# Conditioning of layers 0 and 1 from layer 0's output weights on: blocks of 512 columns in place of groups of 256

**Profiler page.** One profiled execution on the slowest core, in us unless ns is written; L12 is line 12 of the kernel. 1 busy time (PEld: TensorE's weight loads), 2 busy tenths in 40 slices (PEclk: granted clock), 3 DMA queues, 4 the chain that ended last, 5 costly groups with the idle time before them and its releaser, 6 DMA issues.

```text
span 2701.2 us, 54007 instructions
## 1 busy us (share of the span) xinstructions
PE 2604.7 (96%) x22084; PEld 2440.2 (90%) x22084; DVE 1566.8 (58%) x2436; ACT 995.1 (37%) x1119; POOL 137.6 (5%) x178
## 2 busy tenths in 40 slices
PE   7899999999999999999999999999999999999998
PEld 3678788889999999999999999989999999999998
DVE  4464444465445445545556987877764565554654
ACT  2233233332322232222344555545533333333333
POOL 1000151100000000000020001010000000000000
PEclk9999999999999999999999999999999999999999
DMA  9898879889999999999755455455455556555653
GB/s 357 328 290 247 283 241 294 277 267 293 293 299 291 290 298 293 293 291 301 249 174 171 141 164 168 156 165 166 148 184 173 185 172 184 174 184 173 183 174 110
DMA packets 569500, 616.15 MB, mean 228 GB/s; under 512 B 10431, under 2 KB 543133, under 8 KB 568833
## 3 DMA queue, kind: packets, MB, share of 16 engines
q1 hardware_dynamic: 562674, 591.70, 68.9%
q0 software_dynamic: 6720, 22.96, 2.6%
HBM read 602.77 MB, written 13.26 MB: 228 GB/s over the span
## 4 chain that ended last, share of the span: by engine, by line
PE 85%; DVE 5%; DMA 4%; ACT 3%; issue 1%; DVEq 0%; POOL 0%; SPq 0%; ACTq 0%; POOLq 0%
PE ps L809 24%; PE ps L810 24%; PE ps L811 23%; PE pm L862 6%; DMA wide<-in_w_ada 2%; ACT w_hi L1388 2%; DVE w_lo L1866 2%; PE pm L1045 1%; PE pm L897 1%; DMA out_new_hgrn_sample<-st 1%; PE pm L883 1%; DVE h_lo L2043 1%; DVE xa L2038 0%; DMA araw<-in_w_ada 0%; PE pm L1124 0%
## 5 line engine op out<-in xcount | busy, mean ns | idle before, releaser
L1866 DVE TENSOR_TENSOR w_lo<-raw,w_hi 128x1024 fp32r<-128x1024 f32 x720 | 889.7, 1236 | 927.0 <-ACT w_hi L1388 926.3
L1388 ACT ACTIVATE w_hi<-raw 128x1024 fp32r<-128x1024 f32 x720 | 761.3, 1059 | 1261.0 <-PE ps L811 1250.4
L809 PE MATMUL ps<-h_hi,w_hi 128*128 128x264 f32 x3712 | 1085.3, 292 | 15.9 <-DVE h_lo L2043 9.1
L810 PE MATMUL ps<-h_lo,w_hi 128*128 128x264 f32 x3712 | 1065.7, 287 | 0.0
L811 PE MATMUL ps<-h_hi,w_lo 128*128 128x264 f32 x3712 | 1062.8, 286 | 0.0
L809 PEld LDWEIGHTS ps<-h_hi,w_hi 128*128 128x128 f32 x3712 | 707.5, 191 | 46.9 <-issue 42.4
L810 PEld LDWEIGHTS ps<-h_lo,w_hi 128*128 128x128 f32 x3712 | 706.4, 190 | 0.7
L811 PEld LDWEIGHTS ps<-h_hi,w_lo 128*128 128x128 f32 x3712 | 706.0, 190 | 0.0
L809 PE MATMUL ps<-f_hi,w_hi 128*128 128x264 f32 x2048 | 587.8, 287 | 0.0
L810 PE MATMUL ps<-f_lo,w_hi 128*128 128x264 f32 x2048 | 584.7, 285 | 0.0
L811 PE MATMUL ps<-f_hi,w_lo 128*128 128x264 f32 x2048 | 583.2, 285 | 0.0
(11 more groups left out here) (329 smaller groups left out, 1577.2 us busy)
## 6 DMA issues: line engine op xcount, KB each, us to landing
araw<-in_w_ada SPq DMA_DIRECT2D x152, 1024.0 KB, 9.5
raw<-in_mlp_w_up SPq DMA_DIRECT2D x128, 1024.0 KB, 5.9
raw<-in_mlp_w_down SPq DMA_DIRECT2D x128, 1024.0 KB, 5.4
raw<-in_od_w_in SPq DMA_DIRECT2D x48, 1024.0 KB, 5.3
wide<-in_w_ada SPq DMA_DIRECT2D x32, 1024.0 KB, 10.9
raw<-in_ev_w_in SPq DMA_DIRECT2D x32, 1024.0 KB, 7.1
raw<-in_ev_w_out SPq DMA_DIRECT2D x16, 1024.0 KB, 6.0
raw<-in_od_w_out SPq DMA_DIRECT2D x16, 1024.0 KB, 5.4
```

What stands on the lines that cost most here:

```text
L809: nc.tensor.matmul(acc, w_hi[:, slot, cols], xh[:, k, :], start=(k == UK * ends[0]), stop=False)
L810: nc.tensor.matmul(acc, w_hi[:, slot, cols], xl[:, k, :], start=False, stop=False)
L1388: nc.scalar.activation(w_hi[:, u, :], raw[:, p, u, :], ACT.Copy).then_inc(hi_ready, 1)
L1866: nc.vector.tensor_tensor(w_lo[:, p, u, :], raw[:, p, u, :], w_hi[:, u, :].bitcast(F32), ALU.subtract).then_inc(lo_ready, 1)
```

**Timings so far.**

| what | value |
|---|---|
| time, median of 3 runs | 2698.51 us (2696.43 to 2698.6) |
| the profiled execution | 2702.98 us, span 2701.2 us |
| TensorE busy | 2604.7 us, 96% of the span |
| VectorE / ScalarE busy | 1566.8 us (58%) / 995.1 us (37%) |
| chain that ended last | PE 85%, DVE 5%, DMA 4%, ACT 3%; L862 (conditioning groups) 6%, L883 (wide blocks) 1% |
| L862, araw, 128x256 | 2432 records, 149.0 us busy |
| DMA landing, median of a 1 MB load | araw 9.5 us, wide 10.9 us, raw from `mlp_w_up` 5.9 us |
| 700 to 840, 840 to 980, 980 to 1120, 1120 to 1260 us | PE busy 138.47, 138.65, 138.62, 138.73 of 140 us; DMA share 0.94, 0.92, 0.93, 0.93; granted clock 1.00 |

**Reference program.**

```python
D_MODEL = 2048; SEQ = 256; DEC_BATCH = 8; D_FF = 4 * D_MODEL
...
def trunk(x, c, pos0, st_gla, st_pool, st_hgrn, st_conv, p):
    c_act = jax.nn.silu(c)
    for l in range(DEPTH):                       # DEPTH = 2
        mod = (c_act @ p['w_ada'][l] + p['b_ada'][l])[:, None, :]
        sh1, sc1, g1, sh2, sc2, g2 = split_cols(mod, [D_MODEL] * 6)
        h = rms_norm(x, p['norm_mix'][l]) * (1.0 + sc1) + sh1
        y = even_mixer(h, ...) if l % 2 == 0 else odd_mixer(h, ...)   # input weights, recurrence, output weights
        x = x + g1 * y
        h = rms_norm(x, p['norm_mlp'][l]) * (1.0 + sc2) + sh2
        x = x + g2 * sq_relu_mlp(h, p['mlp_w_up'][l], p['mlp_w_down'][l])
    return rms_norm(x, p['norm_final']), ...
```

**Modification.** From `out0` on the conditioning goes in blocks of 512 columns. A block stands in the odd one of two weight groups, after its second unit, and is turned back by four transposes after the third. It is loaded as four 1 MB chunks of 512 rows x 512 columns, each buffer refilled when its chunk of the block before has been multiplied; SyncE issues chunks 0 and 1 ahead of the second half of the odd group, chunk 2 behind it, and chunk 3 between the halves of the next even group. In the MLP chunks 2 and 3 lie in another place than in `out0`. The wait of layer 1 for its conditioning is moved to the new semaphore, and its conv weights are turned in another PSUM bank.

```diff
 WIDE = 512
 QUARTERS = D // WIDE
 WIDES = 2 * QUARTERS
+WIDE_MLP0 = WIDES + (ADA_MLP0 - ADA_OUT0) // 2
+WIDE_LAYER1 = WIDE_MLP0 + 4
+WIDE_ALL = WIDES + (ADA_ALL - ADA_OUT0) // 2
 def ada_cols(a):
         araw_more = [at(f"araw_more{i}", [P, KT // 2, GC], F32, o) for i, o in enumerate((o_z + 24 * T * 4, o_mw))]
         x_rows = at("x_rows", [P, NCH, D], F32, o_h)
...
-            def phase(count, g, view, col, k0=0, rates=None):
-                for i in range(2):
-                    group(g + i, i, view, col(i), k0)
-                    if rates:
-                        ada_group(rates[0] + i, *rates[1](i))
-                with sp.Fori(0, count // 2 - 1) as j:
-                    for p in range(2):
-                        i = 2 * j + (2 + p)
-                        group(g + i, p, view, col(i), k0)
-                        if rates:
-                            ada_group(rates[0] + i, *rates[1](i))
+            def late_chunk(w, c, view, col):
+                if isinstance(w, int) and w == WIDES:
+                    if c < 2:
+                        sp.wait_ge(ada_used, 2 * ADA_OUT0 + (c - 1))
+                    else:
+                        sp.wait_ge(mix_f32, 2)
+                elif isinstance(w, int) and w == WIDE_MLP0 and c >= 2:
+                    sp.wait_ge(h_ready, 2 * KT)
+                else:
+                    sp.wait_ge(wide_used, 4 * w + (c - 3))
+                sp.dma_start((wides if isinstance(w, int) and w < WIDE_MLP0 else wides_late)[c][:, :, :], view[:, 4 * c:4 * c + 4, bass.ds(col, WIDE)]).then_inc(wide_in[c], 16)
+            def two_groups(g, views, cols, k0, swap=0, before=None, block=None):
+                half(g, 0, views, cols[0], k0, 0, swap)
+                if before:
+                    late_chunk(before[0], 3, *before[1:])
+                half(g, 0, views, cols[0], k0, 1, swap)
+                half(g + 1, 1, views, cols[1], k0, 0, swap)
+                if block:
+                    late_chunk(block[0], 0, *block[1:])
+                    late_chunk(block[0], 1, *block[1:])
+                half(g + 1, 1, views, cols[1], k0, 1, swap)
+                if block:
+                    late_chunk(block[0], 2, *block[1:])
             def kview(w):
                 return w.rearrange("(k p) n -> p k n", p=P)
...
+                return w, ada[1], WIDE * (w - WIDE_LAYER1)
             w = kview(io["ev_w_out"][0])
-            for i in range(8):
-                half(G0["out0"] + i, i % 2, w, i * GC, 0, 0, swap=1)
-                if i == 0:
-                    rates0(ADA_OUT0 - 1)
-                half(G0["out0"] + i, i % 2, w, i * GC, 0, 1, swap=1)
-                rates0(ADA_OUT0 + i)
+            g = G0["out0"]
+            half(g, 0, w, 0, 0, 0, swap=1)
+            rates0(ADA_OUT0 - 1)
+            half(g, 0, w, 0, 0, 1, swap=1)
+            half(g + 1, 1, w, GC, 0, 0, swap=1)
+            late_chunk(*wide0(WIDES)[0:1], 0, *wide0(WIDES)[1:])
+            late_chunk(*wide0(WIDES)[0:1], 1, *wide0(WIDES)[1:])
+            half(g + 1, 1, w, GC, 0, 1, swap=1)
+            late_chunk(*wide0(WIDES)[0:1], 2, *wide0(WIDES)[1:])
+            for j in range(1, 4):
+                two_groups(g + 2 * j, w, (2 * j * GC, (2 * j + 1) * GC), 0, 1, wide0(WIDES + j - 1), wide0(WIDES + j))
             def mlp_layer(l):
-                def chunk(f, rates):
-                    g = G0[f"up{l}_0"] + CHUNK_GROUPS * f
-                    for b in range(2):
-                        view, k0 = (up[l], 0) if b == 0 else (down[l], f * KT)
-                        col = (lambda i: f * D + i * GC) if b == 0 else (lambda i: i * GC)
-                        n = CHUNK_GROUPS * f + 8 * b - 8
...
+                def up_weights(f, *blocks):
+                    phase(G0[f"up{l}_0"] + CHUNK_GROUPS * f, up[l], f * D, 0, *blocks)
+                def down_weights(f, *blocks):
+                    phase(G0[f"up{l}_0"] + CHUNK_GROUPS * f + 8, down[l], 0, f * KT, *blocks)
+                if l:
+                    with sp.Fori(0, FF_CHUNKS) as f:
+                        up_weights(f)
+                        down_weights(f)
+                    return
+                up_weights(0, wide0(WIDE_MLP0 - 1), wide0(WIDE_MLP0),
+                           lambda j: (WIDE_MLP0 + j, ada[0], G2 * P + WIDE * j))
+                down_weights(0, wide0(WIDE_LAYER1 - 1), wide1(WIDE_LAYER1), lambda j: wide1(WIDE_LAYER1 + j))
                 with sp.Fori(1, FF_CHUNKS - 1) as f:
-                    chunk(f, l == 0)
-                chunk(FF_CHUNKS - 1, l == 0)
+                    w = WIDE_MLP0 + 8 * f
+                    up_weights(f, wide1(w - 1), wide1(w), lambda j: wide1(w + j))
+                    down_weights(f, wide1(w + 3), wide1(w + 4), lambda j: wide1(w + 4 + j))
+                up_weights(FF_CHUNKS - 1, wide1(WIDE_ALL - 5), wide1(WIDE_ALL - 4), lambda j: wide1(WIDE_ALL - 4 + j))
+                down_weights(FF_CHUNKS - 1, wide1(WIDE_ALL - 1))
             mlp_layer(0)
...
-                def one(i, p, more=None):
+            def gemm(count, g, xh, xl, ready, norm=None, w0=None, chunks=wides_late):
+                def one(i, p, w=None, more=None):
                     def between(u):
-                        if a0 is not None and u == 1:
-                            ada_turn(a0 + i)
+                        if w is not None and u == 1:
+                            wide_half(w, 0, chunks)
+                            wide_half(w, 1, chunks)
+                        if w is not None and u == 2:
+                            wide_turn(w)
                         if more and u == 2:
                             more()
...
-                if w and half == 0:
+            def wide_half(w, half, chunks=wides):
+                if half == 0 and not (isinstance(w, int) and w == 0):
                     pe.wait_ge(wide_rows, w)
                 for c in (2 * half, 2 * half + 1):
-                    i = 4 * w + c
-                    pe.wait_ge(wide_in[i % 4], 16 * (i // 4 + 1))
+                    pe.wait_ge(wide_in[c], 16 * (w + 1))
                     for q in range(4):
-                        last = nc.tensor.matmul(pm[q * CP:(q + 1) * CP, 3, :], c_pad[:, 4 * c + q, :], wides[i % 4][:, q, :],
+                        last = nc.tensor.matmul(pm[q * CP:(q + 1) * CP, 3, :], c_pad[:, 4 * c + q, :], chunks[c][:, q, :],
                                                 start=(c == 0), stop=(c == 3), tile_position=(0, q * CP))
                     last.then_inc(wide_used, 1)
             def wide_turn(w):
                 pe.wait_ge(wide_rows, w + 1)
-                if w:
+                if not (isinstance(w, int) and w == 0):
                     pe.wait_ge(wide_ready, w)
                 for m in range(QUARTERS):
                     last = turn(pm[:, 2, m * P:(m + 1) * P], mod_rows[:, m * P:(m + 1) * P], P)
...
-            gemm(8, G0["out0"], h_hi, h_lo, mix_wait(0), norm=1, a0=ADA_OUT0)
+            pe.wait_ge(mod_ready, ADA_OUT0)
+            gemm(8, G0["out0"], h_hi, h_lo, mix_wait(0), norm=1, w0=WIDES, chunks=wides)
             def mlp_layer(l, hw, norm_of, before_last=None):
                 def chunk(f, norm, mixed):
                     g = G0[f"up{l}_0"] + CHUNK_GROUPS * f
-                    a = ADA_MLP0 + 16 * f
+                    w = WIDE_MLP0 + 8 * f
                     def hidden(u, kk):
                         if kk:
                             return
                         pe.wait_ge(hid_ready, 8 * (FF_CHUNKS * l + f) + (2 * (u + 1) + 1))
-                    gemm(8, g, h_hi, h_lo, hw, a0=a if mixed else None)
-                    gemm(8, g + 8, f_hi, f_lo, hidden, norm=norm, a0=a + 8 if mixed and norm is None else None)
+                    gemm(8, g, h_hi, h_lo, hw, w0=w if mixed else None)
+                    gemm(8, g + 8, f_hi, f_lo, hidden, norm=norm, w0=w + 4 if mixed and norm is None else None)
                 with pe.Fori(0, FF_CHUNKS - 1) as f:
...
-            def lo_phase(count, n, evac, last_next=None, a0=None, a_at=0, ends=False):
-                def body(i, p, nxt, first=False):
-                    if a0 is not None:
-                        ada_rows(a0 + i)
+            def lo_phase(count, n, evac, last_next=None, w0=None, tile0=None, ends=False):
+                def body(i, p, nxt, b=None, first=False):
                     for u in range(NU):
                         if first and u == NU - 1:
                             evac(i, p, n + i)
                         if nxt is not None:
                             lo(nxt, u, 1 - p)
-                        if a0 is not None and u == 2:
-                            ada_add(a0 + i, a0 + a_at + i)
+                        if w0 is not None and b is not None and u == 1:
+                            wide_copy(w0 + b)
+                        if w0 is not None and b is not None and u == 2:
+                            wide_add(w0 + b, tile0 + QUARTERS * b)
                     if not first:
```

(99 more changed lines are left out.)

**After the run.** The edit saved 1.3% of the run time.

The changed kernel takes 2662.12 us (median of 4 runs, 2658.51 to 2665.81) against 2698.56 us of the kernel before: a ratio of 0.9872, 95% interval 0.986 to 0.9884, 36.4 us less.

The account below looks back on a forecast made before the run. TensorE was taken to set the time from layer 0's output projection through its MLP. 32 blocks gaining 0.7 us each, 22 us, plus some 2 us of shrinking data waits, gave 2674 us, range 2664 to 2688.

Parts of the forecast that it names:

- what bounds the kernel: From layer 0's output projection to its MLP's end, TensorE sets the time: 138.5 us busy of each 140.
- The gain per block: Two 256-column groups cost 4.48 us, one 512-column block about 3.8: gain 0.7 us a block, 22 us over 32 blocks.
- the transposes: Turning the conditioning back: the transposes number the same as before, so no gain was counted for them.
- the one group that was read: Group at 912.32 us, between two products, read as costing TensorE 2.14 us, 2.24 with the slower first product.
- the waits for data: Four waits of TensorE for conditioning data, 8.5 us in all, may shrink by some 2 us.
- per-group price: Each 256-column conditioning group costs TensorE 2.24 us between products, so two cost 4.48 us.
- Width: No separate gain named for 512-column records; a block has 32 records, one more costing 0.107 us.
- Boundaries: At 536 us a group's free wait-filling is lost, a transpose's 2.55 us copy wait goes; the two nearly cancel.
- The strongest way to the other side: Last chunk lands late behind two weight halves; TensorE waits 1.2 us per block, 38 us, for 2714 us; slower: 0.05.

**Why the direction was right and the size was not.**

**The main cause.** TensorE set the time beside the conditioning, and it now leaves the products 32 times instead of 64 and no longer waits there for VectorE. Call each time that it leaves them for conditioning matmuls a stay. From the last conditioning group that the change leaves alone to the end of layer 0's MLP the kernel lost 28.7 to 30.2 us (1027.2 to 1028.6 us became 998.4 to 998.5). Of this 17.1 to 18.4 us came with the place of the conditioning alone: with the kernel before left narrow and its groups only moved, from ahead of the products to behind their second unit, the stretch took 1010.1 us and the kernel 2678.1 us. About 15 us of it are the spacing of the groups, and most of the rest are 3.9 us of waits for data that went away at the start. And 10.6 us came with halving the stays: with each wide block cut into two stays the stretch took 1009.0 us and the kernel 2676.3 us, against 998.4 us in one stay. The remaining 1.2 us are the difference of those two kernels. Neither the width nor the longer rows of the loads had a part that shows: two groups in two stays took 28.08 us narrow, with rows of 1 KB, and 28.07 us wide, with rows of 2 KB.

**Direction, and what bounds the kernel: right.** The forecast said that TensorE sets the time there and that every microsecond it saves is one of the whole. The saving per block, 0.85 us, times 32 is 27.2 us, and the stretch was shortened by 28.7 to 30.2. At its start 3.9 us of waits for data went away, and a new wait of 1.5 us came, of the products for the last addition ahead of them, which the forecast did not have.

**The size: too small, and the range missed.** The forecast was 24 us off, 2674 us, with 2664 us as the lower bound; the first measurement was 2662.12 us, 36.4 us off. Two terms of its sum were too small. The gain per block was put at 0.7 us (4.48 for two groups less 3.8 for a block). The block measured 3.77 us, so that side was right, and the transposes gave 0.03 more; what was left out is that 19 of the 43 groups between 612 and 1213 us began later still than the one group that was read, by 0.1 us: 0.48 instead of 0.39 us after the last product. Both are most of the 0.15 us by which the measured gain of 0.85 us is larger, 5 us over 32 blocks. And the waits for data were counted as four with 8.5 us in all, of which 2 us were to go. They are two, at the start of the output projection, 2.09 and 1.81 us long for the matmuls of one group; the other 4.6 us are the same two waits as its weight loads show them. Both went away, 3.9 us. With these and the new wait the sum is 24 + 5 + 2 - 1.5 = 29.5 us, and the stretch shows 28.7 to 30.2. The last 6 us of the first measurement lie outside the stretch. Most of the difference there is not the change's: the rest of the span was 1660 us in that trace of the changed kernel and 1669 in its second, and 1673 and 1668 us in the two of the kernel before; why single executions differ so stays open. Behind the stretch the kernels with wide blocks were 2 to 5 us shorter in every trace, and that is not explained either. A second timing of both gave 31.9 us. The range should have carried this: its width on the fast side was 10 us, from terms of the sum alone.

**What the per-group price was made of: read wrongly.** The forecast took 2.24 us per group as columns and fixed edges, so that merging two groups into a block would save edges. Only part of it was an edge. 32 records of 256 columns take 32 x 0.054 = 1.72 us at the pace that eight and 32 of them show (0.64 and 1.93 us), so 0.52 us or more were left, and of these 0.17 to 0.26 us were a wait for VectorE's addition, which ended 0.12 us ahead of TensorE's first weight load at 58 of the 63 groups after 430 us. Moving the group to where the addition is long done took that away at all of them. Two groups then took 28.08 instead of 28.55 us, 0.47 less or 15 us in all, without merging anything. The change happened to do both, moving and merging, which is luck and the reason why the total nearly came right.

**Width: rightly given no part.** 32 records of 512 columns take nearly as long as 64 of 256: multiplied in two narrow passes inside the same stay, a block needed 3.59 instead of 3.57 us to the next product, and the stretch 1000.2 instead of 998.4 us. The block's columns at 0.1075 us a record take 3.44 us. The Trainium skill bears on it twice: FP8 and Floating Point Precision (TensorE Precision Notes) has true FP32 in four passes through the array, and TensorE: Matmul & The Clock Gate (Wait — 56ns, not 53.3ns?) has N / 2.4 GHz from start to start, with a small fixed part per matmul. An estimate by these pages, for a block's 16 matmuls of 512 columns in four passes each, the four column groups taken as running at once, is 16 x 4 x 512 / 4 / 2.4 GHz = 3.41 us; the trace agrees, with 3.44 us at a granted clock of 1.00.

**Boundaries: right to within 2 us.** The forecast had the group that filled a wait at the start of the MLP nearly cancel against the 2.55 us that a transpose no longer waits. From the sums of squares ahead of the MLP to those behind it the kernel took 903.08 us and then 880.17, 22.9 us less (21.9 in the second traces); 28 blocks at 0.85 us are 23.8.

**The strongest way to the other side: did not come.** TensorE waiting for a late last chunk of each block would have cost 38 us. TensorE waited for no chunk of the blocks that the change made, in either trace of the changed kernel; the chunks land in 9.1 and 9.5 us (medians of the two sets of buffers), as the groups did before (9.5).

**What to carry to other kernels.**

Side work that interrupts a saturated TensorE has a price per stay beside its columns. Here it was 0.33 to 0.37 us when nothing had to be waited for: a block cost 3.77 us, of which its columns are 3.44, and one stay more in two weight groups made them 28.07 instead of 27.70 us. Make fewer and longer stays, and place each where the result it depends on is long there; a pause that the profile calls "issue" just ahead of it is worth comparing with the end of the instruction on the other engine that it depends on. Read the spacing of several periods, not one, and when the difference is about a per cent, compare one stretch of the trace that holds the change as well as the times.

**What the runs showed of the hardware that was not expected.**

- Instructions of half the width streamed at the same pace, even though each brings its own weight load: 64 records of 256 columns with four column groups took 3.59 us to the next product, 32 of 512 took 3.57.
- The granted clock over the same code ahead of the change differed between runs (0.95, 0.97 and 0.95 against 0.98, 1.00 and 0.97 in three windows of 100 us), and the time at which the same instruction was reached with it, from 395.4 to 403.1 us in seven traces; no run shows what sets it. From 540 to 1400 us, where TensorE was busy over 98% of the time, the granted clock was 1.00 in all seven traces, and the stretch that holds this part repeated to 0.2 and 1.3 us.
